# Hybrid attention and retention encoder layer on 8 cores: last projection in half visits, interleaved with attention, retention and out-projection

## The chip, the cores and the metric

One Trainium2 chip, all 8 cores, one launch. Each core owns 768 tokens (6 tiles of 128) of one of two sequences: cores 0 to 5 the sample of 4096 tokens, cores 6 and 7 the prompt of 1024. There is no traffic between cores; each computes for itself what it needs of the other tokens. The metric is the device time of the slowest core in microseconds.

## The reference, cut to what matters

All in float32. A group A of 8 heads of 64 does neighbourhood attention over a grid of 64 columns, with windows of 8 rows by 16 columns; a group B of 4 heads of 128 does bidirectional retention in chunks of 128.

```
mod = silu(c) @ w_ada + b_ada -> shift, scale, gate
h   = rms_norm(x) * (1 + scale) + shift
qa, ka, va, ga, qr, kr, vr, gr = split(h @ w_in)          # 8 x 512 columns
qa, ka = rms_norm per head;  na = softmax(qa ka + rpb, window) va * silu(ga)
qr, kr = rotary(qr), rotary(kr)
fwd, bwd = retention_chunkwise(...)                        # o_intra + o_cross, a state per direction
ret = rms_norm(fwd + bwd) * silu(gr)
y   = x + gate * (concat(na, ret) @ w_out)
```

## The kernel before, in words

**Precision.** Projections keep float32 accuracy by splitting: x into x_hi (ScalarE copy, rounded) and x_lo (GpSimd difference), weights into w_hi (ScalarE) and w_lo (VectorE). A product over 1024 inputs and 512 outputs is 8 blocks of 3 matmuls (hi hi, hi lo, lo hi) of 128x512.

**Visits.** The projection runs in 54 visits, one tile of tokens each, two halves of 512 columns (n = 0, 1) per visit, in four groups with two of the eight 512-column weight blocks each: A (visits 0 to 31, retention keys and values of all tokens), B (32 to 41, attention keys and values of 10 tiles), C (42 to 47, attention queries and gate of the 6 own tiles) and D (D0 = 48 to 53, retention queries and gate). The memory of the weights is reused: blocks of C stand in w_hi[0], w_hi[1], those of D in w_hi[2], w_hi[3].

**Retention** of tile n (the six own tiles, in reverse order) is done between the D visits: rotate on VectorE, transposes of queries and keys (turn_retention, L1439 and L1444), scores (L1453), the forward state (L1459), the backward state (L1463), and the values within the chunk (L1471); ScalarE and VectorE scale and add the parts (begin_part L820, cross_part L1171, next_backward L1182, finish_part L1189); part is stored to part_d.

**Attention** follows when all visits are done. A unit is 4 rows by 32 columns of queries (128), there are 6. For each of the 8 heads: score (L1485, 480 keys), add_bias (VectorE L1202, adds what GpSimd's mask_table L700 has put into `biased`, with the minimum), exponentiate (ScalarE L846), turn_probs (L1540, four transposes), take_probs (ScalarE L856 for even heads, VectorE L1271 for odd ones), and for each pair value (L1554, 16 matmuls). At the end of a unit take_out (L862), turn_out (L1563), invert, scale_unit (L1285). All keys (kT, 5 MB) and both tables of biases lie in SBUF; queries (1 MB a unit, in two copies of 64 partitions) and values come by unit. The result goes through HBM (na_d) from units to tiles. In the last two units ScalarE and VectorE split w_out (L927, L1328).

**Out-projection** by tile: gate product on GpSimd (L711), square (L870), mean (L1291, L1294), power (GpSimd L714), o_mix (L1302), turn_mix (L1572), o_high (L876), o_low (L1310), project_out (L1597), finish (L1344, L1346) and the store of y.

**Order.** Every engine has its own queue, worked strictly in order and written out by hand; semaphores say when a buffer is free or full. SP issues all the loads and stores of this part, in the order of its own loop, and a wait of SP holds all that is behind it. Before the change TensorE's loop of the attention stage is:

```
for j in (2 * p, 2 * p + 1):
    turn_probs(j)
    if j + 3 < STEPS:
        score(j + 3)
```

and that of the visits sets half visits of 24 matmuls with no gap among the matmuls of one half.

## Time and profile before

| | |
|---|---|
| runs | 905.44, 900.34, 898.92 us; median 900.34 |
| the profiled execution | span of the slowest core 898.5 us (its time outside the span is not listed apart from this; the cores span 889.0 to 898.5) |
| TensorE busy | 833.0 us, 93% |
| VectorE, ScalarE, GpSimd busy | 517.6, 304.8, 267.5 us |
| DMA | 153.18 MB, mean 170 GB/s, queue 1 at 56.8% of 16 engines |
| chain that ended last | PE 69%, DMA 16%, issue 5%, DVE 5%, SPq 2% |

Times are from the first instruction of the span. PE is TensorE's matmul, PEld its weight load, DVE VectorE, ACT ScalarE, POOL GpSimd, SP the engine that issues DMAs; L12 is line 12 of the kernel before. Matmuls overlap, so a busy TensorE need not be at its peak: the distance from start to start tells the rate. PEclk is the granted clock of TensorE as a share of full speed, in tenths in the slices:

```profile
PE   0798999999999999999999999999998678698998
PEclk9999999999999999999999999999999789899999
```

### The profile page before, as it was taken

The numbers are of one execution on the slowest core, as the hardware profiler recorded it, in microseconds if no ns is written. First come the engines' busy times: TensorE is split into PE (matmuls) and PEld (weight loads), VectorE is DVE, ScalarE is ACT, GpSimd is POOL, SyncE is SP. The second block draws the span as 40 slices with busy tenths as digits, with TensorE's granted clock in tenths as the row PEclk, the third lists the DMA queues.
The fourth block names the chain that finished last, engine by engine and source line by source line (L and its number), as shares of the span: only waits on it lengthen the run. The fifth ranks groups of instructions, "written<-read, shape, count | busy, mean of one in ns | idle before, by whom it ended". The sixth has DMA issues, their size and how long they took to land.

```text
span 898.5 us, 11964 instructions; the slowest of 8 cores (889.0 to 898.5 us)
## 1 busy us (share of the span) xinstructions
PE 833.0 (93%) x4268; PEld 689.2 (77%) x4268; DVE 517.6 (58%) x929; ACT 304.8 (34%) x603; POOL 267.5 (30%) x179
## 2 busy tenths in 40 slices
PE   0798999999999999999999999999998678698998
PEld 0687878887888888888888887887887566577786
DVE  5896375343655654653258845885654544686553
ACT  0523322322333333453223323443312244764110
POOL 1222243231322222221233333442311244552220
PEclk9999999999999999999999999999999789899999
DMA  8994936965322322342674448645564879973651
GB/s 252 337 207 146 294 124 137 220 201 171 127 103 103 102 101 99 139 162 104 190 215 121 122 122 247 191 113 151 186 223 172 248 187 242 248 169 101 212 173 56
DMA packets 82330, 153.18 MB, mean 170 GB/s; under 512 B 28511, under 2 KB 45663, under 8 KB 78047
## 3 DMA queue, kind: packets, MB, share of 16 engines
q1 hardware_dynamic: 80984, 152.34, 56.8%
q8 instruction: 34, 0.56, 0.3%
q10 hardware_dynamic: 1287, 0.08, 0.1%
q14 instruction: 25, 0.20, 0.1%
HBM read 124.03 MB, written 32.29 MB: 174 GB/s over the span
## 4 chain that ended last, share of the span: by engine, by line
PE 69%; DMA 16%; issue 5%; DVE 5%; SPq 2%; ACT 1%; POOL 1%; DVEq 0%; ACTq 0%; POOLq 0%
PE bank L1393 53%; PE bank L1597 5%; DMA q_block<-q_d 5%; PE bank L1398 3%; DMA part_d<-part 3%; DMA ada<-in_ada 2%; DMA xT<-in_xT 2%; DMA x_tok<-in_x 2%; DMA w_raw<-in_w_out 2%; PE bank L1485 2%; PE bank L1554 1%; PE bank L1540 1%; SPq L340 1%; PE bank L1430 1%; DVE bias L1013 1%
## 5 line engine op out<-in xcount | busy, mean ns | idle before, releaser
L1393 PE MATMUL bank<-w_hi,x_hi 128*128 128x512 f32 x864 | 347.4, 402 | 5.3 <-DVE w_lo L999 5.0
L1393 PE MATMUL bank<-w_hi,x_lo 128*128 128x512 f32 x864 | 339.3, 393 | 0.0
L1393 PE MATMUL bank<-w_lo,x_hi 128*128 128x512 f32 x864 | 339.0, 392 | 0.0
L650 POOL TENSOR_TENSOR x_lo<-xT,x_hi 128x1024 fp32r<-128x1024 f32 x54 | 131.8, 2440 | 361.1 <-ACT x_hi L731 361.1
L1393 PEld LDWEIGHTS bank<-w_hi,x_hi 128*128 128x128 f32 x864 | 164.1, 190 | 40.7 <-POOL x_lo L650 5.0
L1393 PEld LDWEIGHTS bank<-w_lo,x_hi 128*128 128x128 f32 x864 | 163.9, 190 | 34.3 <-issue 2.2
L1393 PEld LDWEIGHTS bank<-w_hi,x_lo 128*128 128x128 f32 x864 | 163.6, 189 | 34.6
L1069 DVE SCALAR_TENSOR_TENSOR y<-bank,x_rstd,bias 128x512 f32<-128x512 f32 x108 | 80.5, 747 | 92.1 <-PE bank L1393 81.8
L731 ACT ACTIVATE x_hi<-xT 128x1024 fp32r<-128x1024 f32 x54 | 57.2, 1059 | 109.4 <-PE bank L1393 66.2
L757 ACT ACTIVATE k_dec<-k_rot,expo 128x128 f32<-128x128 f32 x104 | 33.3, 391 | 153.3 <-DVE k_rot L1091 148.9
L700 POOL TENSOR_TENSOR biased<-table,row_mask 128x480 f32<-128x480 f32 x48 | 49.0, 1028 | 50.7 <-ACT probs L846 40.1
L660 POOL TENSOR_TENSOR stat<-stat,minus_half 128x8 f32<-128x8 f32 x16 | 30.6, 1912 | 101.6 <-DVE stat L1125 101.6
L999 DVE SCALAR_TENSOR_TENSOR w_lo<-w_raw,mod,w_hi 128x512 fp32r<-128x512 f32 x48 | 51.6, 1108 | 2.2 <-ACT w_hi L745 0.5
L1202 DVE CUSTOM_DVE_ANT_0 biased<-bank,biased 128x480 f32<-128x480 f32 x48 | 30.7, 654 | 30.6 <-PE bank L1485 30.4
L1485 PE MATMUL bank<-kT,q_block 128*128 128x480 f32 x96 | 35.4, 457 | 13.1 <-DMA q_block<-q_d 13.1
L1013 DVE SCALAR_TENSOR_TENSOR bias<-w_raw,mod,bias 128x512 f32<-128x512 f32 x42 | 46.1, 1099 | 0.9
L846 ACT ACTIVATE probs<-biased,neg_max 128x480 f32<-128x480 f32 x48 | 33.2, 693 | 26.6 <-DVE neg_max L1202 26.3
L1033 DVE TENSOR_SCALAR x_sum<-x_sum 128x1 f32<-128x1 f32 x32 | 4.8, 153 | 64.9 <-ACT x_tok L735 64.9
L1597 PE MATMUL bank<-w_hi,m_hi 128*128 128x512 f32 x96 | 37.9, 394 | 0.0
L1597 PE MATMUL bank<-w_hi,m_lo 128*128 128x512 f32 x96 | 37.4, 390 | 0.0
L1597 PE MATMUL bank<-w_lo,m_hi 128*128 128x512 f32 x96 | 37.4, 389 | 0.0
L655 POOL TENSOR_TENSOR x_rstd<-x_sum,minus_half 128x1 f32<-128x1 f32 x32 | 31.9, 998 | 17.5 <-DVE x_sum L1033 17.5
(136 smaller groups left out, 938.7 us busy)
## 6 DMA issues: line engine op xcount, KB each, us to landing
xT<-in_xT SPq DMA_DIRECT2D x54, 512.0 KB, 4.0
x_tok<-in_x SPq DMA_DIRECT2D x32, 512.0 KB, 4.6
w_raw<-in_w_in SPq DMA_DIRECT2D x12, 1024.0 KB, 9.1
ada<-in_ada SPq DMA_DIRECT2D x9, 1024.0 KB, 13.5
q_block<-q_d SPq DMA_DIRECT2D x12, 512.0 KB, 11.7
v_strip<-v_d SPq DMA_DIRECT2D x6, 960.0 KB, 10.0
kT_d<-head_parts SPq DMA_DIRECT2D x40, 128.0 KB, 2.6
kT<-kT_d SPq DMA_DIRECT2D x4, 1280.0 KB, 9.0
```

Source lines behind the costliest of these rows:

```text
L650: nc.gpsimd.tensor_tensor(x_lo[:, v % 2], xT[:, v % 2], x_hi[:, v % 2].bitcast(F32), ALU.subtract).then_inc(lo_made, 1)
L655: nc.gpsimd.tensor_tensor(x_rstd[:, v:v + 1], x_sum[:, v:v + 1], minus_half[:, 0:1], ALU.pow).then_inc(rstd_made, 1)
L700: nc.gpsimd.tensor_tensor(rows(biased[j % 4][:]), rows(tables[u % 2][:, h]), row_mask[:, u // KINDS].unsqueeze(2).to_broadcast([P, KR, KC] ...
L731: nc.scalar.activation(x_hi[:, v % 2], xT[:, v % 2], ACT.Copy).then_inc(hi_made, 1)
L757: last = nc.scalar.activation(k_dec[:, v % 2, head(h)], k_rot[:, v % 2, head(h)], ACT.Copy, scale=decay_w[:, h, v:v + 1])
L846: nc.scalar.activation(probs[:, j % 4], biased[j % 4][:], ACT.Exp, scale=-1.0, bias=neg_max[:, j % 4:j % 4 + 1], accum_out=sums[:, j // NH ...
L999: V.scalar_tensor_tensor(out=w_lo[b % 4][:, k], in0=raw[:, k], scalar=mod[:, 0, k:k + 1], in1=w_hi[b % 4][:, k].bitcast(F32), op0=ALU.mult ...
L1013: V.scalar_tensor_tensor(out=acc, in0=raw[:, k], scalar=mod[:, 1, k:k + 1], in1=acc, op0=ALU.mult, op1=ALU.add).then_inc(w_shifted, 1)
L1069: V.scalar_tensor_tensor(out=(y1 if n else y0)[:, v % 2], in0=proj_bank(v, n)[:], scalar=x_rstd[:, slot(v):slot(v) + 1], in1=bias[:, b % 4 ...
L1393: last = T.matmul(to, x[:, par, k], wt[b % 4][:, k], start=(k == 0 and j == 0), stop=(k == KB - 1 and j == 2))
L1485: last = T.matmul(bank[j % 4][:, 0:KEYS], q_block[u % 2][:, p, h], keys[:, r0:r0 + KR, c0:c0 + KC], start=(p == 0), stop=(p == 1))
L1597: last = T.matmul(bank[2 * par + n][:], m[:, par, k], wt[2 + n][:, k], start=(k == 0 and j == 0), stop=(k == KB - 1 and j == 2))
```

## The change

Up to visit 47 all stays but for small things: the gate of group C is stored by units in two DMAs. From visit 48 on the order of every engine is new.

- The D visits are cut into 12 **half visits** e (first all n = 0 of the six tiles, then all n = 1, in banks 0 and 1), and the tile's xT is loaded, copied and subtracted again for the second. A half is 8 **blocks** of 3 matmuls. The output halves (u, n) are 8 blocks each as well; 192 blocks in all.
- 27 **turns** t take 5 to 7 blocks each (BLOCKS_IN) and set between them one **step** of attention (two heads of a unit, 24 steps): scores of step t - 1, transposed probabilities and values of step t - 2, transposed output of step t - 3. Tile n of retention has its first part in the turn behind the one that ends half visit n (RET_IN: turns 2, 3, 4, 6, 7, 8) and the rest in the next. w_out is split in turns 10, 11, 17 and 18, four pieces each; the mix of unit u is made in turns 13, 14, 18, 20, 25, 26 and turned in the next. After the turns come 32 blocks of output with turn_mix(5) behind the first 8.
- kT is loaded for a pair of heads and a strip of 12 key rows (12 loads), the table for a pair of heads and a kind (24 loads), queries and values by step (2 DMAs of 128 KB and one of 240 KB in rows of 512 bytes). take_probs of the first head is VectorE's, of the second ScalarE's; both use bank 6. The scores use banks 4 and 5, the output bank 7, retention banks 2 and 3.
- The output of attention stays in SBUF (na_out, one of four a unit); na_d is gone. Out-projection goes by units of 4 rows by 32 columns, so part_d, ag_d and rg_d are stored and x is read in this order, and the host puts y back.

```diff
-STEPS = UNITS * NH
 PAIRS = NH // 2
+STEPS = UNITS * PAIRS
 A0, B0, C0, D0 = 0, SLOTS, SLOTS + len(REGION), SLOTS + len(REGION) + OWN
-VISITS = D0 + OWN
+HALVES = 2 * OWN
+BLOCKS_IN = [6] * 16 + [6, 6, 6, 7, 7] + [5, 5, 5, 5, 6, 6]
+TURNS = len(BLOCKS_IN)
+BLOCKS_BY = list(accumulate(BLOCKS_IN, initial=0))
+OUT_ORDER = [(0, 0), (1, 0), (0, 1), (1, 1)] + [(u, n) for u in range(2, UNITS) for n in range(2)]
+MIX_IN = {13: 0, 14: 1, 18: 2, 20: 3, 25: 4, 26: 5}
+RESIDUAL_IN = {17: [0, 1], 21: [2], 22: [3], 26: [4]}
+W_OUT_IN = {10: 0, 11: 4, 17: 8, 18: 12}
...
+RET_IN = {t + 1: e for t in range(TURNS) for e in ended(t) if e < OWN}
...
+    def load_queries(s):
+        i, p, k = step(s)
+        at_least(sp, scored, 2 * (s - 1))
+        if s % (PAIRS * KINDS) == 0:
+            for stored in heads_stored:
+                sp.wait_ge(stored, 64 * len(REGION) // 2 + 128 * (i + 1))
+        for copy in (slice(0, NHD), slice(NHD, P)):
+            sp.dma_start(q_step[s % 2][copy].bitcast(F32).rearrange("d a h t -> d a (h t)"),
+                         q_d[:, :, i * KINDS + k, 2 * p:2 * p + 2].rearrange("a d h t -> d a (h t)")
+                         ).then_inc(q_in[s % 2], 16)
...
+    store_heads(D0 - 2)
+    sp.wait_ge(projected, 2 * D0)
+    load_table(0)
+    load_kT(0)
+    load_xT(D0 + 2)
+    load_queries(0)
+    load_trig(D0 + 1)
+    load_forward(0)
+    load_backward(0)
+    sp.wait_ge(aff0, D0)
+    sp.dma_start(ret_gain[:], a["ret_gain"].partition_broadcast(P)).then_inc(ret_gain_in, 16)
+    store_y1(D0 - 1)
+    for t in range(TURNS):
+        if t == 1:
+            store_heads(D0 - 1)
+        if t + 1 < STEPS:
+            load_table(t + 1)
+            if (t + 1) % KINDS == 0:
+                load_kT((t + 1) // KINDS)
+        for e in ended(t - 1):
+            if e + 3 < HALVES:
+                load_xT(D0 + e + 3)
+        if t == 8:
+            load_w_out(0)
+        if t == 16:
+            load_w_out(1)
+        if t in RET_IN and RET_IN[t] > 0:
+            load_own_values(RET_IN[t])
+            load_forward(RET_IN[t])
+        if t + 1 in RET_IN and RET_IN[t + 1] > 0:
+            load_keys(RET_IN[t + 1])
+        if t - 1 in RET_IN and RET_IN[t - 1] > 0:
+            load_backward(RET_IN[t - 1])
+        if t + 1 < STEPS:
+            load_queries(t + 1)
+        for e in ended(t - 1):
+            if e + 2 < OWN:
+                load_trig(D0 + e + 2)
+        if t - 1 in RET_IN:
+            store_part(RET_IN[t - 1])
+        for e in ended(t - 2):
+            if e >= OWN:
+                store_y1(D0 + e)
+        if t < STEPS:
+            load_values(t)
+        for u in RESIDUAL_IN.get(t, ()):
+            load_residual(u)
+        if t + 1 in MIX_IN:
+            load_parts(MIX_IN[t + 1])
+        for f in out_ended(t - 1):
+            store_y(f)
...
+    for t in range(TURNS):
+        for e in ended(t - 1):
+            if e + 2 < HALVES:
+                low(D0 + e + 2)
+        if t < STEPS:
+            mask_table(2 * t)
+            mask_table(2 * t + 1)
+        for e in ended(t - 1):
+            if e >= OWN:
+                gain(e - OWN)
+        if t in MIX_IN:
+            o_power(MIX_IN[t])
+            gate_unit(MIX_IN[t])
...
+    for t in range(1, TURNS):
+        for e in ended(t - 1):
+            if e + 2 < HALVES:
+                high(D0 + e + 2)
+        if t - 1 in RET_IN:
+            begin_part(RET_IN[t - 1])
+        for e in ended(t - 1):
+            if e >= OWN:
+                gate_silu(D0 + e)
+        if t - 1 < STEPS:
+            exponentiate(2 * (t - 1))
+        if 0 <= t - 2 < STEPS:
+            take_probs(t - 2)
+        if t in RET_IN:
+            take_turned(RET_IN[t])
+        if t - 1 in MIX_IN:
+            o_high(MIX_IN[t - 1])
+        if t - 1 < STEPS:
+            exponentiate(2 * (t - 1) + 1)
+        if t in W_OUT_IN:
+            for p in range(4):
+                w_out_high(W_OUT_IN[t] + p)
+        if t in MIX_IN:
+            o_square(MIX_IN[t])
+        if 0 <= t - 2 < STEPS:
+            take_out(t - 2)
+    o_high(UNITS - 1)
...
+    for t in range(1, TURNS):
+        if t - 1 in RET_IN:
+            weigh(RET_IN[t - 1])
+        for e in ended(t - 1):
+            affine_half(e)
+        for f in out_ended(t - 1):
+            finish(f)
+        if 0 <= t - 3 < STEPS:
+            scale_out(t - 3)
+        if 0 <= t - 2 < STEPS:
+            take_probs(t - 2)
+        for e in ended(t - 1):
+            if e < OWN:
+                rotate(D0 + e)
+        if t - 1 in RET_IN:
+            cross_part(RET_IN[t - 1])
+        if t - 1 < STEPS:
+            add_bias(2 * (t - 1))
+        if t - 1 in RET_IN:
+            finish_part(RET_IN[t - 1])
+        if t - 1 < STEPS:
+            add_bias(2 * (t - 1) + 1)
+        if t - 1 in RET_IN and RET_IN[t - 1] + 1 < OWN:
+            next_backward(RET_IN[t - 1])
+        if 0 <= t - 2 < STEPS:
+            invert(t - 2)
+        if t in W_OUT_IN:
+            for p in range(4):
+                w_out_low(W_OUT_IN[t] + p)
+        if t in MIX_IN:
+            o_mean(MIX_IN[t])
+            o_mix(MIX_IN[t])
+        if t - 1 in MIX_IN:
+            o_low(MIX_IN[t - 1])
+    finish(7)
+    o_low(UNITS - 1)
+    for f in range(8, HALVES):
+        finish(f)
...
-    for p in range(STEPS // 2):
-        for j in (2 * p, 2 * p + 1):
-            turn_probs(j)
-            if j + 3 < STEPS:
-                score(j + 3)
-        if p == STEPS // 2 - 1:
-            turn_mix(0)
-        if p > 0:
-            value(p - 1)
-        if p % PAIRS == 2 and p > PAIRS:
-            turn_out(p // PAIRS - 1)
-    value(STEPS // 2 - 1)
-    turn_out(UNITS - 1)
...
+    for t in range(TURNS):
+        c = BLOCKS_BY[t]
+        blocks(c, c + 1)
+        if 0 <= t - 3 < STEPS:
+            turn_out(t - 3)
+        blocks(c + 1, c + 2)
+        if 0 <= t - 2 < STEPS:
+            turn_probs(2 * (t - 2))
+        if t - 1 in RET_IN:
+            cross_backward(RET_IN[t - 1])
+        blocks(c + 2, c + 3)
+        if 0 <= t - 1 < STEPS:
+            score(2 * (t - 1))
+        if t - 1 in RET_IN:
+            intra(RET_IN[t - 1])
+        blocks(c + 3, c + 4)
         if t == 0:
+            turn_heads(D0 - 1)
+        if 0 <= t - 2 < STEPS:
+            turn_probs(2 * (t - 2) + 1)
+        if t in RET_IN:
+            turn_queries(RET_IN[t])
+        if t - 1 in MIX_IN:
+            turn_mix(MIX_IN[t - 1])
+        blocks(c + 4, c + 5)
+        if t == 0:
+            sum_bias(6)
+        if 0 <= t - 1 < STEPS:
+            score(2 * (t - 1) + 1)
+        if t in RET_IN:
+            turn_keys(RET_IN[t])
+        blocks(c + 5, BLOCKS_BY[t + 1])
+        if t == 0:
+            sum_bias(7)
+        if 0 <= t - 2 < STEPS:
+            value(t - 2)
+        if t in RET_IN:
+            score_retention(RET_IN[t])
+            cross_forward(RET_IN[t])
+    c = BLOCKS_BY[TURNS]
+    blocks(c, c + KB)
+    turn_mix(UNITS - 1)
+    blocks(c + KB, 2 * KB * HALVES)
```

Here ended(t) gives the half visits whose last block is in turn t, out_ended(t) the output halves; blocks(a, b) runs blocks a to b - 1, of project_half(e, k) below 96 and of project_out(f, k) above. project_out waits at its first block for m_lo_made of its unit, and score(j) for add_bias(j - 2). o_high(1) waits for the end of all half visits.

## Rows read from the trace of the kernel before

**Rows 1.** Cores: span and mean granted clock.
```profile
core 3: 898.5 us, clock 0.977
```
**Rows 2.** Chain that ended last: start us, us, what; D visits, attention, output.
```profile
607.62 10.94 PE bank L1393 x48
...
618.99 0.86 PE bank L1379 x2
...
639.76 0.89 PE bank L1463 x8
640.65 5.46 PE bank L1393 x24
...
647.00 0.44 PE bank L1439 x4
...
797.97 1.02 PE bank L1554 x16
798.99 0.58 PE bank L1540 x4
...
853.76 0.87 PE bank L1572 x8
```
**Rows 3.** Stages: busy us by engine (instructions), PEclk, DMA share, GB/s.
```profile
705.00:820.00 115.00, 90.83 (x750) 72.32 (x751) 70.31 (x169) 66.11 (x156) 54.17 (x52) 0.87 0.84 211
...
613.10:898.50 285.40, 251.73 (x1569) 207.40 (x1567) 154.79 (x327) 98.81 (x216) 83.82 (x73) 0.94 0.64 184
```
**Rows 4.** TensorE's waits: line, released by, us in total, times, longest.
```profile
PE bank L1485 <- DMA q_block<-q_d: 13.1, 5, 6.5
```
**Rows 5.** Timeline of SP's issues: start us, us, what; D's start and the end.
```profile
614.81 0.59 SPq L325 DMA_DIRECT2D xT<-in_xT  x1
...
896.00 0.33 SPq L628 DMA_DIRECT2D y<-y_out  x1
```
**Rows 6.** Timeline of GpSimd and VectorE, retention (us in brackets: idle before, releaser).
```profile
641.97 2.40 POOL L650 TENSOR_TENSOR x_lo<-xT,x_hi 128x1024 fp32r<-128x1024 f32 x1 [8.47 <-ACT x_hi L731]
...
644.32 1.34 POOL L683 TENSOR_TENSOR y<-y,ret_gain 128x512 f32<-128x512 f32 x1
...
642.08 4.25 DVE L1182 SCALAR_TENSOR_TENSOR b_state<-b_state,expo,kvb_in 128x128 f32<-128x128 f32 x4
```
**Rows 7.** Timeline of VectorE, making a mix.
```profile
813.10 0.68 DVE L1291 TENSOR_REDUCE o_stat<-squared 128x4 f32<-128x512 f32 x1
...
825.92 1.14 DVE L1302 SCALAR_TENSOR_TENSOR mix<-part_in,o_stat,rg_in 128x128 f32<-128x128 f32 x4 [1.12 <-POOL o_stat L714]
830.77 1.29 DVE L1310 TENSOR_TENSOR m_lo<-bank,m_hi 128x512 fp32r<-128x512 f32 x2 [3.71 <-ACT m_hi L876]
```
**Rows 8.** Timeline of ScalarE: weight pieces, a table load, exp, square.
```profile
602.80 2.55 ACT L745 ACTIVATE w_hi<-w_raw,mod 128x512 fp32r<-128x512 f32 x4
...
629.73 1.28 ACT L802 ACT_TABLE_LOAD   x1
631.03 0.63 ACT L802 ACTIVATE y<-y 128x512 f32<-128x512 f32 x1
...
810.67 0.69 ACT L846 ACTIVATE probs<-biased,neg_max 128x480 f32<-128x480 f32 x1 [0.61 <-DVE neg_max L1202]
...
812.36 0.62 ACT L870 ACTIVATE squared<-part_in 128x512 f32<-128x512 f32 x1
```
**Rows 9.** GpSimd: timeline of a mix, and the mask additions' group (page, part 5).
```profile
814.07 1.01 POOL L714 TENSOR_TENSOR o_stat<-o_stat,minus_half 128x4 f32<-128x4 f32 x1 [2.87 <-DVE o_stat L1294]
815.05 1.27 POOL L711 TENSOR_TENSOR mix<-na_in,ag_in 128x512 f32<-128x512 f32 x1
...
L700 POOL TENSOR_TENSOR biased<-table,row_mask 128x480 f32<-128x480 f32 x48 | 49.0, 1028 | 50.7 <-ACT probs L846 40.1
```
**Rows 10.** Stretches with mostly tables, then mostly queries in flight; columns of rows 3.
```profile
715.00:720.00 5.00, 3.52 (x11) 3.10 (x12) 2.00 (x6) 0.79 (x2) 0.00 (x0) 0.50 1.07 407
...
730.00:735.00 5.00, 2.45 (x19) 2.15 (x20) 0.63 (x3) 0.79 (x2) 1.65 (x2) 0.72 1.03 195
```

More of the change, by code:

```diff
@@ new lines, in o_mix, with o_low @@
+            def o_mix(u):
+                par = u % 2
+                dve.wait_ge(o_rstd, u + 1)
+                dve.wait_ge(o_gated, u + 1)
+                for h in range(RH):
+                    last = V.scalar_tensor_tensor(out=mix[:, par, HALF + h * RHD:HALF + (h + 1) * RHD], in0=part_in[par][:, head(h)],
+                                                  scalar=o_stat[:, 2, h:h + 1], in1=rg_in[par][:, head(h)], op0=ALU.mult, op1=ALU.mult)
+                last.then_inc(mixed, 1)
+            def o_low(u):
+                dve.wait_ge(m_hi_made, u + 1)
+                for j in range(2):
+                    last = V.tensor_tensor(m_lo[u % 2][:, 4 * j:4 * j + 4].rearrange("p k t -> p (k t)"), bank[2 + j][:],
+                                           m_hi[u % 2][:, 4 * j:4 * j + 4].rearrange("p k t -> p (k t)").bitcast(F32), ALU.subtract)
+                last.then_inc(m_lo_made, 1)
@@ L1348, in _ @@
-            for t in range(OWN):
-                if t + 1 < OWN:
-                    o_mean(t + 1)
-                    o_mix(t + 1)
-                    o_low(t + 1)
-                finish(t)
+            dve.wait_ge(h_turned, D0 - B0)
+            make_within()
+            for t in range(1, TURNS):
[32 more added lines that the diff above has]
+                    o_low(MIX_IN[t - 1])
@@ new lines, in project_out @@
+            def project_out(f, k):
+                u, n = OUT_ORDER[f]
+                if k == 0:
+                    pe.wait_ge(m_lo_made, u + 1)
+                    if f < 2:
+                        pe.wait_ge(aff1, D0 + OWN)
+                    else:
+                        pe.wait_ge(o_scaled, f - 1)
+                if u == 0:
+                    pe.wait_ge(w_out_lo, n * KB + k + 1)
+                for j, (m, wt) in enumerate(((m_hi, w_hi), (m_hi, w_lo), (m_lo, w_hi))):
+                    last = T.matmul(bank[f % 2][:], m[u % 2][:, k], wt[2 + n][:, k], start=(k == 0 and j == 0),
+                                    stop=(k == KB - 1 and j == 2))
+                if k == KB - 1:
+                    last.then_inc(o_projected, 1)
@@ L1442, in turn_retention, with blocks, turn_queries @@
+            def blocks(first, end):
+                for c in range(first, end):
+                    if c < KB * HALVES:
+                        project_half(c // KB, c % KB)
+                    else:
+                        project_out(c // KB - HALVES, c % KB)
+            def turn_queries(n):
+                pe.wait_ge(rotated, B0 + n + 1)
                 at_least(pe, part_crossed, n)
                 for h in range(RH):
-                    last = T.transpose(bank[6][:, head(h)], rk_in[n % 2][:, head(h)], ident[:])
+                    last = T.transpose(bank[2][:, head(h)], k_rot[:, n % 2, head(h)], ident[:])
+                last.then_inc(q_turned, 1)
@@ new lines, in turn_out, with turn_mix @@
+            def turn_out(s):
+                pe.wait_ge(out_taken, s + 1)
+                T.transpose(bank[7][:, P:2 * P], out_T[:], ident[:]).then_inc(out_turned, 1)
+            def turn_mix(u):
+                pe.wait_ge(mixed, u + 1)
+                at_least(pe, m_lo_made, u)
+                if u == 0:
+                    pe.wait_ge(part_made, OWN)
+                for k in range(KB):
+                    last = T.transpose(bank[2 + k // 4][:, k % 4 * P:(k % 4 + 1) * P], mix[:, u % 2, k * P:(k + 1) * P], ident[:])
+                last.then_inc(mix_turned, 1)
@@ L1687, in join @@
         ends = starts[1:] + [tokens // P]
[L1688 removed]
+        tiles = [got[c]["y"].reshape(STRIPS, KINDS, 2, 2, STRIP_COLS, D).transpose(0, 2, 3, 1, 4, 5).reshape(OWN, P, D) for c in cores]
+        parts = [tile[:e - s].reshape(-1, D) for tile, s, e in zip(tiles, starts, ends)]
         return np.concatenate(parts)[None]
```

815 lines of the change are left out of this document (349 added, 466 removed).

## The prediction

> **What bounds the kernel now.** I read the cores first, then stages, then the chain of waits, then single engines around the places that the change touches. The slowest core spans 898.5 us at a clock of 0.977 [rows 1]. The three runs have a median of 900.34, so 1.8 us lie outside this span; I add them at the end. Up to visit 48 (D0) TensorE is packed. The last projection starts 5.46 us into the piece of 48 matmuls at 607.62, so at 613.1 [rows 2]. From there to the end are 285.4 us, with the clock at 0.94 and the DMA engines busy for 0.64 [rows 3]. In the attention stage (705 to 820) TensorE is busy for 90.8 of 115 us at a clock of 0.87, DMA for 0.84: it waits for queries, five times and 13.1 us in all, and loses clock in and after the idle time [rows 3, 4].
>
> **Floor of the new tail.** The change keeps TensorE's matmuls from 613.1 on and orders them anew. Prices in [rows 2]: a half visit of 24 matmuls 5.46; 24 of them (12 D halves, 12 output halves) 131.0. Two bias sums at 0.86 and one head transpose of four at 0.44: 2.2. Retention, per tile four groups at 0.89 and two transposes of four at 0.44: 4.44, six times 26.6. An attention step of two heads: 0.58 + 0.44 transposes, two scores at about 0.44 (the price of the transposes beside them), values 1.02, so 2.92, 24 times 70.1. Output transposes, one a step, a quarter of 0.58: 3.5. Mix transposes six at 0.87: 5.2. Sum 238.6. The end, from the last matmul at about 894.5 to the span's end, stays: 4.0 (its store is issued at 896.00 [rows 5]). Floor 242.6; so 285.4 - 242.6 = 42.8 us are idle or slow clock now, and that is all that can be won. Saved for nothing beside this: na_d's stores and loads. Added for nothing as long as TensorE is the bound: six more loads of xT, six more x_hi on ScalarE and x_lo at 2.40 on GpSimd [rows 6], more issues on SP.
>
> **What the interleaving puts back.** A plain turn is 6 blocks (24 matmuls are 8 blocks, so 0.68 each), one step and a transpose: 4.1 + 2.9 = 7.0. I follow each engine's written order through it. T is a turn's end; its second score ends at T - 1.7, ahead of a block and the values.
>
> *Ordinary turns:* add_bias 0.7 (as wide as the 0.68 pass of [rows 7]), exp 0.69 with 0.1 of its accumulator read not overlapped [rows 8] end at T - 0.15, then take_out, a copy of 128 columns where o_square's 512 take 0.62 [rows 8]; I take 0.4: T + 0.25. The next turn wants it at T + 0.68. Covered; if a block were missing it would not be, and turns 21 to 24 with 5 blocks have none after the second score: 0.25 each, **1.0**.
>
> *Splitting w_out (turns 10, 11, 17, 18):* four w_hi pieces stand ahead of take_out on ScalarE. A piece is as wide as o_square, 0.62 less 0.1 that neighbours overlap, so 2.1 for four (four scaled ones took 2.55 [rows 8], the upper end). take_out ends at T + 2.4, turn_out wants it at T + 0.68, and turn_out is second in TensorE's queue with all blocks behind it: 1.8 each in 10, 11 and 17, **5.4**.
>
> *Mix of a unit (turns 13, 14, 18, 20):* after exp at T - 0.15 come o_square 0.62 [rows 8], the reduction 0.68 and a small scaling 0.2 [rows 7], power 1.01 and then gate_unit 1.27 on GpSimd [rows 9], o_mix 1.14 [rows 7]. With hand-overs of 0.1 that ends at T + 4.9. VectorE works in order, so the next turn's affine_half (0.7) or finish (two passes, 1.4), scale_out (0.2) and take_probs (0.7) come behind it. Take_probs ends at T + 6.5 or 7.2, while turn_probs of the second head wants the bank at 0.68 + 0.15 + 0.68 + 0.44 + 0.68 + 0.44 + 0.68 = T + 3.7. So 2.8 in turns 14 and 15, **5.6**; 3.5 less the seventh block 0.7 behind turn 20, **2.8**; turn 18 has the w_out pieces ahead of it as well, 2.1 and 3.5: **5.6**. o_high(1) in turn 15 waits for the end of all half visits and holds exp, **0.7**. turn_mix(4) in turn 26 waits **0.5**.
>
> *The tail:* in turn 26 VectorE has o_mean(5) and o_mix(5) written ahead of o_low(4), and the first block behind the turns needs o_low(4). turn_mix(4) ends 4.0 into the turn; o_high 1.1 (two passes such as o_square), o_square 0.6, mean 0.9, power 1.1, gate 1.35, mix 1.1, o_low 1.29 [rows 7 to 9] end at 11.4; TensorE is there after 5.6: **5.8**.
>
> *The start:* SP waits for visit 47's projection and then loads a table, kT, an xT and the queries, 2.06 MB, issued from 614.8. Such loads moved 407 GB/s with the tables and 195 with queries [rows 10]: 0.26 MB at 195 and 1.8 at 407 are 5.8 us, 2 more for issue and 2 for landing: 623.6. score(0) wants them after turn 0 (with head transposes and bias sums 6.3) and three blocks, at 621.5: **2.1**. Landings of such loads were late before by 13.1 us in five waits [rows 4].
>
> *Retention turns (2, 3, 4, 6, 7, 8):* rotate is four VectorE passes, about 2.2, with both operands in SBUF, now in the turn where GpSimd runs x_lo (2.40) and two mask additions. The trace shows what that does: four small b_state pieces at 642.08 took 4.25, until both x_lo (641.97) and the next GpSimd operation (644.32) were over [rows 6]. GpSimd goes straight on, so one pass slips in per operation. Rotate could run from 2.7 to 4.9 of its turn; with x_lo until 4.0 and two masks of 1.03 [rows 9] behind it, it ends at 7.9 in turns 2 and 6, 3.0 later. In the other four ScalarE is free earlier for high, x_lo ends at 2.5 and rotate at 6.3, 1.4 later. turn_queries, add_bias and part sums follow it in VectorE's order: 2.7 twice and 0.9 four times, **9.0**.
>
> The Trainium skill (SBUF — State Buffer, section "Who interferes with whom") calls this an exclusive lock of a port pair that VectorE and GpSimd share, held for a whole instruction. By that rule the blocked pieces are no accident of one place; what it does at its full price is rival C.
>
> ScalarE now alternates silu and exp in six turns, so 12 table loads at 1.28 [rows 8]. In such a turn take_out, high, a load, silu and a load end at T + 4.6, exp at 5.4 and take_probs at 5.9, where the values want it: nothing. The Trainium skill (ScalarE: Activation LUTs, "What ACT_TABLE_LOAD costs") adds a drain of about 1.4 us to each switch; here the silu began at 631.03, as the load that began at 629.73 [rows 8] ended, so the sum stays without it; with it some 2 us a turn would come on top.
>
> Sum: 1.0 + 5.4 + 5.6 + 2.8 + 5.6 + 0.7 + 0.5 + 5.8 + 2.1 + 9.0 = 38.5. 42.8 - 38.5 = 4.3 won: a span of 894.2, with 1.8 outside it **896.0**. One per cent (9 us) is what a measurement of this kernel can tell.
>
> **Unknowns, bounded.** Switching between block and step 150 times: nothing to 0.05 each (48 matmuls in 10.94 against 24 in 5.46 is 0.02 [rows 2]), up to 7. Waits counted above may share slack: down to half. DMA: rival B.
>
> **Rivals.**
> A, *the cover holds* (0.35): waits at turn ends shrink because the side engines run ahead more than their order suggests; only start and tail (7.9) stay for certain, of the other 30.6 half or none. 42.8 - 7.9 - 15.3 = 19.6 won, or 34.9: 881 or 865. For it: VectorE was busy for 154.8 and ScalarE for 98.8 of 285 us [rows 3]. Against it: each wait above is a written order, not a load.
> B, *DMA becomes the bound* (0.13), slower. Queries now come in 1 KB pieces and values in 512 byte pieces, 11,520 of these; tables are loaded 24 times by pairs of heads, kT 12 times: 21 MB instead of 9. A turn moves 0.51 MB of queries and values, 0.88 of kT and table, 0.39 of xT. At 195 and 407 GB/s [rows 10] that is 2.6 + 3.1 = 5.7 us, under 7.0. Were a small piece as dear as a large one, at least half the rate: 5.2 + 3.1 = 8.3, 1.3 over in 15 turns, 20 us: 916. It decides when the queue's work passes 7.0 a turn, above 0.97 busy from turn 9 on.
> C, *the lock at its full price* (0.11), slower: not only rotate but the y additions, w_lo, b_state and mix passes meet a mask addition each turn. A b_state group lost 3 us to two GpSimd operations in [rows 6], so 1.5 to each. Twelve further meetings on the path that sets the end, of the more than 40 groups of such passes, are 18 us: 914. For it: in a turn x_lo and two masks now share 7 us with VectorE's passes. Against it: in most turns the masks are done before the passes with two SBUF operands begin.
> Mine, within 1%: 0.41.
>
> **Numbers.** Predicted 896. B and C reach 916, A 865; for 8 in 10 I take 870 to 917 and leave out full cover and B with C together. The forecast's own range, half the waits shared on one side, switches on the other, is 883 to 907. Faster by over 1%: A, 0.35. Within: mine, 0.41. Slower: B and C, 0.24.
>
> **What would show it.** Span from D0's first block to the end near 281 us. TensorE's clock 0.98 or more after 613. Its wait in turn_probs for VectorE's probs_T copy, 2 to 4 us behind each mix; on out_T 1.8 behind each group of w_out pieces; one of about 6 on m_lo at the first output block after the turns. DMA share near 0.75. Rotate passes of 1 to 2 us instead of 0.69. The forecast falls if the waits behind mix are under 1 us (A), or if queries, values or tables release TensorE for more than 10 us in turns 9 to 23 (B).

## The result and the profile after

The changed kernel takes **988.87 us** (987.72 to 989.06, four runs), the kernel before 901.41 in the same comparison: a ratio of 1.097, 95% interval 1.0933 to 1.1006. That is 87.5 us slower, where 896 (870 to 917) was predicted. The prediction was wrong in its number, its range and its sign. The profiled execution took 987.72 us and spans 985.9, so 1.8 lie outside the span, as before the change. Excluded from comparisons here are executions in which one half of the chip ran disturbed.

The stretch from the first half visit to the end, as in the second row of [rows 3], columns as there (us, then busy us and instructions of PE, PEld, DVE, ACT, POOL, then clock, DMA share, GB/s), of the kernel after:

```profile
613.10:985.90 372.80, 278.84 (x1565) 221.67 (x1563) 158.25 (x363) 119.89 (x250) 96.93 (x78) 0.87 0.53 173
```

It grew from 285.4 to 372.8 us. TensorE is busy for 278.84 of it instead of 251.73, 27.1 us more for the same matmuls. The mean granted clock is 0.87, not 0.94; scaled by these two, 251.7 us become 272.0, so an estimated 20 of the 27 go with the clock, and the rest is not traced. TensorE is idle for 94.0 instead of 33.7: 60.3 us more. VectorE is busy for 3.5 us more, GpSimd for 13.1 and ScalarE for 21.1, but none of them for more than 43% of the stretch, and the DMA engines' share fell to 0.53. So no engine and no transfer rate bounds the stretch; waits between them do, and the clock is lower where there are more of them, lowest in the middle:

```profile
780.00:900.00 120.00, 75.99 (x405) 59.53 (x405) 46.66 (x101) 39.45 (x77) 31.59 (x29) 0.80 0.47 154
```

The clock's two levels are 1.2 and 2.4 GHz; 0.80 is a mean of both over a stretch in which TensorE is busy for 76 of 120 us.

I measured every turn from the end of one step's values to the end of the next's, read from TensorE's timeline (a turn's number is that of the prediction). Turns 10, 13 and 17 take 7.3 us, turn 20 with its seventh block 8.0, and turns 22 to 25 take 6.4 to 6.6, close to the forecast of 7.0, 7.7 and 6.3 to 6.6. The others don't. Below, in us, are these lengths on the slowest core of the kernel after and of six experiments; "start" is from 613.1 to the end of turn 2. The start and turn 3 differ from core to core: on the eight cores of the kernel after they are 24.6 to 32.9 and 12.6 to 18.3, so nothing is read from them below. Turn 14 is 21.8 to 23.5 on all eight.

```
turn            start   3    4    5    6    7    8    9    11   12   14   15   16   17   18   19   21
after            29.7 18.3 17.5 16.7 12.6 12.7 18.4 16.7 12.3 10.5 23.1 14.7 19.4  7.3 22.2 16.4 13.9
two parts        34.4 16.1 12.5 10.9 15.4 12.6 12.5 18.2 12.9 10.2 24.1 14.4 19.7  7.3 20.2 18.0 14.3
SP's order       32.7 15.7 19.2 16.8 12.9 12.6 17.4 16.2 12.1 11.2 16.7 14.7  9.5  7.3 14.8 18.8 12.9
three together   35.3 13.9 12.5 11.9 16.2 12.6 13.2 18.6 11.1 13.1 16.3 13.8  9.6  7.3 13.1 18.8 13.7
+ ScalarE issues 31.6 17.3 13.7 12.6 13.7 13.6 13.6 14.8 10.1 10.9 17.3 14.2  9.6 13.6  7.9 19.4 14.8
+ mix later      32.8 13.7 12.9 11.0 16.1 12.6 12.5 18.4 12.1 11.5 14.6  9.1  9.6  7.3 15.4 13.2  8.0
+ both           34.3 16.9 12.5 10.9 14.8 13.0 12.5 17.7 10.5 11.5 14.6  9.5 11.1 10.2  8.6 13.7 10.0
```

(The last three rows are the kernel of the row "three together" with one more change, or with both.)

What they waited for is in the waits of the kernel after (engine, line, what released it: us in total, times, longest):

```profile
POOL biased L713 <- DMA table<-table_d: 35.0, 5, 12.4
ACT part L855 <- DMA part_d<-part: 31.5, 4, 8.6
PE bank L1605 <- DVE probs_T L1269: 30.5, 6, 10.6
PE bank L1575 <- ACT part L855: 19.8, 5, 4.2
DVE y L1126 <- DMA rg_d<-y: 11.1, 2, 7.7
DVE y_out L1327 <- DMA x_in<-in_x_units: 10.9, 1, 10.9
ACT squared L908 <- DMA rg_in<-rg_d: 6.2, 1, 6.2
PE bank L1524 <- DVE m_lo L1313: 6.0, 1, 6.0
```

and in SP's own:

```profile
SPq L493 <- PE bank L1591: 151.1, 19, 14.8
```

Most of these are for a short transfer or for what stands behind one, and L493 is load_queries: in the middle of its turn SP stands for TensorE to score, and all it has to issue behind this is late.

The retention turns show the first pattern. The chain of the kernel after (start us, us, what):

```profile
661.50 8.18 DMA part_d<-part
...
679.66 7.83 DMA part_d<-part
...
720.59 8.26 DMA part_d<-part
...
738.74 8.90 DMA part_d<-part
```

part is one buffer: begin_part of a tile waits until the store of the tile before has landed. SP's and ScalarE's timelines (start us, us, line, what; in brackets the idle time ahead and what ended it):

```profile
659.02 1.23 SPq L493 DMA_DIRECT2D q_step<-q_d  x2
...
660.93 1.10 SPq L528 DMA_DIRECT2D part_d<-part  x2
```

```profile
669.76 1.14 ACT L855 ACTIVATE part<-bank,expo 128x128 f32<-128x128 f32 x4 [7.35 <-DMA part_d<-part]
```

The store is issued behind the queries at 660.93, its landing frees ScalarE at 669.76, and TensorE's intra then waits for ScalarE (3.86 us here). Note that this wait is as old as the kernel: the chain of before had three such pieces in its last projection, which the prediction did not read. The first is below; the others began at 667.83 and 685.73 and took 8.93 and 8.95. The pieces start 18.5 and 17.9 us apart there, and 18.2 and 18.2 apart in each pair above: the loop through the one buffer takes as long as before. What changed is what TensorE has to do beside it. Before, it was busy for 88.3 of 91.9 us, in the row below; after, for 94.8 of the 118.0 us from 642 to 760.

```profile
649.33 9.58 DMA part_d<-part
```

```profile
613.10:705.00 91.90, 88.32 (x467) 74.95 (x466) 49.29 (x90) 23.42 (x44) 19.39 (x12) 0.98 0.56 188
```

Before, a visit gave a tile two halves' worth of blocks to hide it. Now a turn has six blocks.

Turn 14 shows the second pattern. SP issues the store of rg behind the queries, and the load of rg_in must wait for that store to land; then the square of the mix, ScalarE's out_T behind it and TensorE's turn_out come late:

```profile
784.01 1.29 SPq L493 DMA_DIRECT2D q_step<-q_d  x2
785.34 1.09 SPq L413 DMA_DIRECT2D rg_d<-y  x2
...
794.98 0.42 SPq L546 DMA_DIRECT2D rg_in<-rg_d  x1
```

```profile
799.01 0.63 ACT L908 ACTIVATE squared<-part_in 128x512 f32<-128x512 f32 x1 [6.21 <-DMA rg_in<-rg_d]
```

```profile
799.86 0.47 PE L1623 MATMUL bank<-ident,out_T 128*128 128x128 f32 x1 [5.97 <-ACT out_T L895]
```

### The profile page after: what moved, and what is told of

Its sections match the earlier page's. It is cut to its first block, busy times and chain, and to the rows that moved or that the text cites. A ratio compares the mean times of both kernels' runs of the same rounds, so it can differ in the third digit from the quotient of the medians.

```text
span 985.9 us, 12241 instructions; the slowest of 8 cores (975.0 to 985.9 us)
## 1 busy us (share of the span) xinstructions
PE 859.7 (87%) x4268; PEld 703.2 (71%) x4268; DVE 522.2 (53%) x965; ACT 326.6 (33%) x637; POOL 280.5 (28%) x185
## 4 chain that ended last, share of the span: by engine, by line
PE 59%; issue 13%; DMA 13%; DVE 6%; SPq 5%; POOL 2%; ACT 2%; POOLq 0%; DVEq 0%; ACTq 0%
PE bank L1452 44%; PE bank L1524 4%; DMA part_d<-part 3%; DMA xT<-in_xT 3%; PE bank L1457 3%; PE bank L1508 2%; DMA ada<-in_ada 2%; DMA x_tok<-in_x 2%; SPq L493 1%; PE bank L1605 1%; SPq L430 1%; DMA f_in<-f_d 1%; DVE mix L1306 1%; PE bank L1575 1%; DMA rg_d<-y 1%
## 5 line engine op out<-in xcount | busy, mean ns | idle before, releaser
L1452 PE MATMUL bank<-w_hi,x_hi 128*128 128x512 f32 x768 | 307.5, 400 | 5.9 <-DVE w_lo L1040 4.8
L675 POOL TENSOR_TENSOR x_lo<-xT,x_hi 128x1024 fp32r<-128x1024 f32 x60 | 146.3, 2438 | 385.5 <-ACT x_hi L766 384.7
L1452 PEld LDWEIGHTS bank<-w_hi,x_hi 128*128 128x128 f32 x768 | 145.2, 189 | 37.1 <-POOL x_lo L675 6.1
L1452 PEld LDWEIGHTS bank<-w_hi,x_lo 128*128 128x128 f32 x768 | 144.8, 189 | 30.7
L1452 PEld LDWEIGHTS bank<-w_lo,x_hi 128*128 128x128 f32 x768 | 145.2, 189 | 30.1 <-issue 1.7
L1110 DVE SCALAR_TENSOR_TENSOR y<-bank,x_rstd,bias 128x512 f32<-128x512 f32 x96 | 71.5, 747 | 78.8 <-PE bank L1452 73.3
L766 ACT ACTIVATE x_hi<-xT 128x1024 fp32r<-128x1024 f32 x60 | 63.4, 1056 | 119.9 <-PE bank L1452 67.0
L713 POOL TENSOR_TENSOR biased<-table,row_mask 128x480 f32<-128x480 f32 x48 | 49.2, 1040 | 86.2 <-ACT probs L880 51.2
L1605 PE MATMUL bank<-ident,probs 128*120 128x128 f32 x192 | 33.9, 307 | 30.5 <-DVE probs_T L1269 30.5
L1524 PE MATMUL bank<-w_hi,m_hi 128*128 128x512 f32 x96 | 44.8, 466 | 16.0 <-issue 10.0
L1605 PEld LDWEIGHTS bank<-ident,probs 128*120 128x120 f32 x192 | 26.8, 155 | 39.8 <-issue 34.3
L1508 PE MATMUL bank<-w_hi,x_hi 128*128 128x512 f32 x96 | 49.4, 515 | 1.6 <-POOL x_lo L675 1.6
```

The lines of the kernel that those rows point to most:

```text
L675: nc.gpsimd.tensor_tensor(x_lo[:, v % 2], xT[:, v % 2], x_hi[:, v % 2].bitcast(F32), ALU.subtract).then_inc(lo_made, 1)
L713: nc.gpsimd.tensor_tensor(rows(biased[j % 4][:]), rows(table[s % 2][:, h]), row_mask[:, step(s)[0]].unsqueeze(2).to_broadcast([P, KR, KC]) ...
L766: nc.scalar.activation(x_hi[:, v % 2], xT[:, v % 2], ACT.Copy).then_inc(hi_made, 1)
L1110: V.scalar_tensor_tensor(out=(y1 if n else y0)[:, v % 2], in0=proj_bank(v, n)[:], scalar=x_rstd[:, slot(v):slot(v) + 1], in1=bias[:, b % 4 ...
L1452: last = T.matmul(to, x[:, par, k], wt[b % 4][:, k], start=(k == 0 and j == 0), stop=(k == KB - 1 and j == 2))
L1508: last = T.matmul(to, x[:, par, k], wt[2 + n][:, k], start=(k == 0 and j == 0), stop=(k == KB - 1 and j == 2))
```

## The experiments

The first four say which of three waits holds how much. They were compared with runs of the kernel before on their own chip (median 903.70), the last four on another (901.29); where the two sets meet, or meet the kernel after, the ratios to before are what can be compared. Differences in us below are of medians. Those from the kernel after go across two comparisons, and for the first set the ratio's interval alone is 1.1 to 1.2% to either side, or 10 us.

### part in two buffers

```
-        part, b_state1 = ...
+        parts = [part, nc.alloc_sbuf_tensor_at("part_b", ..., offset=bias_at + HALF * 4)]
-                at_least(act, part_stored, 32 * n)
+                at_least(act, part_stored[n % 2], 32 * (n // 2))
```

> The changed kernel with two buffers for the retention part sum (the second in bias memory that is free by then), so that begin_part of a tile waits for the store of the last tile but one. Theory L (late transfers): the one part buffer is stored by SP at the end of a turn, lands about 8 us later, and ScalarE, in order, stands in begin_part (31.5 us in 4 waits on ScalarE, about 33 us of the chain that ended last). Then turns 3, 4, 5, 8 and 9 fall from 16 to 18 us towards 11 and the time falls by 22 to 32 us, to 957 to 967. Rival O (written order of the side engines and their lock holds the turns anyway): the wait moves to VectorE's rotate and the sums, under 10 us won, above 979.

Measured: 979.22 us in one run, some 10 less than after (12 by the ratio, 1.084 against 1.097). In the profile the wait for part_d is gone, and turns 4, 5 and 8 came from 16.7 to 18.4 us down to 12.5, 10.9 and 12.5, as theory L had them; turns 6 and 9 became 2.8 and 1.5 us longer. In the place of the wait another appeared that had stood behind it, in the waits of this kernel:

```profile
DVE b_state L1244 <- DMA kvb_in<-kvb_d: 15.9, 4, 8.3
```

So the retention wait is real, and part of what it held is now held by kvb_in, also loaded late and into one buffer. The time does not bear theory L out: it expected 22 to 32 us, and the 9.7 measured are what rival O allowed (under 10, above 979). One run counts here, so the size is rough; the turns are read from a profile and don't rest on it.

### SP's order

rg_d's stores come first in SP's turn, the three inputs of a unit are loaded ahead of the queries, and the first two residuals ahead of the second w_out.

```
 for t in range(TURNS):
     if t == 1:
         store_heads(D0 - 1)
+    for e in ended(t - 2):
+        if e >= OWN:
+            store_y1(D0 + e)
...
+    if t + 1 in MIX_IN:
+        load_parts(MIX_IN[t + 1])
     if t + 1 < STEPS:
         load_queries(t + 1)
```

> The changed kernel with another order of SP alone: stores of gated retention (rg_d) first in a turn, loads of a unit's parts ahead of the next queries, the first two residual tiles ahead of the second half of w_out. Theory L: VectorE waits 11 us for these stores, ScalarE 6 for parts and SP 7 for their cause, VectorE 11 for x_in; with hand-overs 20 to 32 us are won, 957 to 969. Rival O: the mix turns 14, 15, 18, 19 and 21 (14 to 24 us each against 7) are long by the chain square, mean, power, gate, mix, which stands; under 12 us won.

Measured: 967.52 us, ratio 1.0705 (1.059 to 1.0819), 21 us less than after, and the interval lies apart from that of after (1.0933 to 1.1006). Theory L holds, near its lower end; rival O's under 12 us does not fit. Turn 14 fell from 23.1 to 16.7, turn 16 from 19.4 to 9.5, turn 18 from 22.2 to 14.8: 23.7 us in three turns. The waits of VectorE for rg_d (11.1 us) and x_in (10.9) and of ScalarE for rg_in (6.2) are gone from the waits of this kernel. No instruction was taken away. The order of issue alone, with the DMA engines at 0.53 in the mean, is worth 2% of this kernel. Three moves were made at once; what each gave alone was not measured.

### o_low ahead of o_mean

```
+                if t - 1 in MIX_IN:
+                    o_low(MIX_IN[t - 1])
                 if t in MIX_IN:
                     o_mean(MIX_IN[t])
                     o_mix(MIX_IN[t])
-                if t - 1 in MIX_IN:
-                    o_low(MIX_IN[t - 1])
```

> The changed kernel with o_low written ahead of o_mean and o_mix on VectorE where both fall in one turn (14, 26). The prediction priced this place, the first output block behind the turns, at 5.8 us and the trace shows 6.0: 5 to 6 us less, 983 to 984. If the wait is only taken over by turn_mix(5): under 2 us.

Measured: 981.51 us, ratio 1.0859 (1.0743 to 1.0976), 7.4 less in the median; the interval overlaps that of after, so the times alone don't settle it. The profile does: the wait of 6.0 us for m_lo at L1524 is 1.1 in this kernel, and from the last step's values to the span's end are 34.2 us instead of 41.5. The two kernels before this one, which lack the edit, have 41.8 and 41.1 there, the one with all three 34.3. This is the tail's term of the sum (5.8), and it holds, somewhat larger.

### All three together

> The changed kernel with the three edits together. Theory L: the three gains add, 50 to 65 us, 924 to 939, still slower than before, since the mix chain and the splitting of w_out stay in the turns' path. Rival O: less than 25 us, above 963, the other waits taking over.

Measured: 949.65 us, ratio 1.0497 (1.0384 to 1.061). The three gains (10, 21, 7) add to 38 and 39 came; that lies between what theory L expected (50 to 65) and rival O (under 25), so they add, but each was smaller than thought. The kernel stays 46 us above before. Its largest waits for memory have other names now: GpSimd's for the table is 54.2 us in nine waits, TensorE's for probs_T 20.5 in five, VectorE's for kvb_in 18.9 in four.

### Queries and values issued by ScalarE

Is it still SP, standing at load_queries? Here ScalarE issues them, at points where their waits are already met.

```
                 if t - 1 < STEPS:
                     exponentiate(2 * (t - 1))
+                    load_values(t - 1)
...
                     exponentiate(2 * (t - 1) + 1)
+                if t + 1 < STEPS:
+                    load_queries(t + 1)
```

> The kernel with the three mendings (part twice, stores and loads re-ordered on SP, o_low ahead of o_mean; 949.7 us), and now load_queries and load_values issued by ACT, at points of its turn where what they wait for has already happened, so that SP no longer stands at them. Theory L (what is left is mostly SP standing, so that the table, f_in, kvb_in, w_out and stores behind it are late): 928 to 938 us; the wait of POOL for the table (54 us in sum) falls under 25, and turns 6 and 9 (16.1 and 19.1 us) come to 12 to 14. Theory O (what is left is the chain of waits between the engines within a turn): 945 to 953 us, the turns hardly change.

Measured: 948.82 us, ratio 1.0521 (1.0479 to 1.0562): the same as without. That is theory O's time (945 to 953), and theory L, which wanted 928 to 938 us, falls for what is left. SP is free of that wait and stands at others instead, 88.9 us at store_y's and 43.9 at the stores of rg_d; GpSimd's wait for the table is down from 54.2 us, not to the 25 expected, and the time is not down:

```profile
POOL biased L690 <- DMA table<-table_d: 35.0, 5, 16.2
```

Turns 6 and 9 did fall nearly as expected, to 13.7 and 14.8 us, but turn 17 rose by 6.3. The standing of SP at load_queries, 151 us in the kernel after and 104.7 in the one with three mendings, was thus no measure of its harm. That what was urgent behind it had already been moved ahead would explain this; it was not tried apart.

### The mix later

In the kernel with three mendings turn 13 ends with these values, at T = 786.9:

```profile
785.85 1.09 PE L1624 MATMUL bank<-probs_T,v_step 120*64 120x128 f32 x16
```

VectorE's timeline in turn 14 is

```profile
787.30 0.69 DVE L1303 TENSOR_REDUCE o_stat<-squared 128x4 f32<-128x512 f32 x1 [1.30 <-ACT squared L914]
788.02 0.17 DVE L1306 TENSOR_SCALAR o_stat<-o_stat 128x4 f32<-128x4 f32 x1
790.65 4.61 DVE L1313 SCALAR_TENSOR_TENSOR mix<-part_in,o_stat,rg_in 128x128 f32<-128x128 f32 x4 [2.46 <-POOL mix L734]
...
796.04 0.68 DVE L1276 COPY probs_T<-bank 120x512 f32<-120x512 f32 x1
```

beside GpSimd's

```profile
788.27 1.01 POOL L739 TENSOR_TENSOR o_stat<-o_stat,minus_half 128x4 f32<-128x4 f32 x1 [7.30 <-DVE o_stat L1306]
789.26 1.29 POOL L734 TENSOR_TENSOR mix<-na_out,ag_in 128x512 f32<-128x512 f32 x1
790.51 2.35 POOL L679 TENSOR_TENSOR x_lo<-xT,x_hi 128x1024 fp32r<-128x1024 f32 x1
792.81 2.03 POOL L717 TENSOR_TENSOR biased<-table,row_mask 128x480 f32<-128x480 f32 x2
```

and TensorE's

```profile
796.86 1.08 PE L1612 MATMUL bank<-ident,probs 128*120 128x128 f32 x4 [5.92 <-DVE probs_T L1276]
```

The chain of the prediction is all here, in its order and at its times up to the mix: the mix was to start at T + 3.8 and started at T + 3.7. It was to end at T + 4.9 and ended at T + 8.3, and all of the difference is the mix itself, 4.61 instead of 1.14, which runs while GpSimd goes through x_lo and the masks. The experiment takes the mix out of the way: o_mix between the two add_bias of the next turn, turn_mix behind the second score, o_high behind the second exponentiate.

```
                     add_bias(2 * (t - 1))
+                if t - 1 in MIX_IN:
+                    o_mix(MIX_IN[t - 1])
                 if t - 1 < STEPS:
                     add_bias(2 * (t - 1) + 1)
```

> The same kernel of 949.7 us with SP's order left, and the mix moved: o_mix stands on VectorE between the two add_bias of the turn after, turn_mix on TensorE behind the second score, o_high on ACT behind the second exponentiate. Theory M (in turns 14, 15, 19 and 21 VectorE stands at o_mix for POOL's power and gate, and holds the next turn's affine_half and probs_T): these four turns, 62.5 us in sum, come to 36 to 46, 926 to 936 us. Theory L (they are long because of the table and the inputs of the unit that land late): the four turns stay over 54 in sum, 943 to 950 us.

Measured: 933.24 us, ratio 1.0352 (1.0311 to 1.0393). The four turns come from 62.6 to 44.9 us, 17.7 less, at the upper end of what theory M gave (46). TensorE's waits for probs_T fell from 20.5 us in five to 4.0 in one. The median is 16.4 us lower, though on another chip, and the ratios' intervals still touch; the next run repeats the comparison on one chip. Theory M holds. The stretch in this kernel:

```profile
613.10:928.30 315.20, 264.05 (x1569) 209.76 (x1568) 157.27 (x363) 120.35 (x250) 96.97 (x79) 0.93 0.64 206
```

Against the kernel after it is idle for 51.2 us instead of 94.0 and busy for 264.0 instead of 278.8, at a clock of 0.93. The busy time is still 12.3 over before, the idle time 17.5.

> Both of the above in one kernel. If they are independent their gains add: 905 to 925 us, beside the 902 of the kernel before. If they cover each other (one wait hides behind the other), it comes no lower than the better of the two by more than 5 us.

Measured: 932.43 us, ratio 1.0351 (1.0316 to 1.0386). That is within 5 us of the better of the two, as the second case of the expectation has it, but not because one wait hides behind the other: one of the two gains is nothing. Against the kernel with ScalarE's issues, on the same chip, the mix is worth 1.7% again (1.0521 to 1.0351, intervals apart), and issuing from ScalarE nothing again. This kernel is the one that the last experiment is measured against.

### x_lo cut to an eighth

> The kernel with both, which leaves out seven eighths of x_lo in 14 of the last halves (POOL's operation of 2.4 us becomes one of about 0.4 us; the stale values stay). It prices POOL's long operation and VectorE's standing beside it. Theory C (the lock has its full price): 10 to 20 us less than the kernel with both. Theory of the cover (POOL and VectorE have the time beside TensorE's blocks): within 3 us of it; between them, the shares.

The edit, which leaves the values of seven eighths stale in the last ten x_lo (ten, not the 14 that the expectation names):

```
+ks = slice(0, 1 if v >= D0 + 2 else KB)
-tensor_tensor(x_lo[:, v % 2], xT[:, v % 2], ...)
+tensor_tensor(x_lo[:, v % 2, ks], xT[:, v % 2, ks], ...)
```

Measured: ratio 1.028 (1.0236 to 1.0324) against 1.0351 (1.0316 to 1.0386), which is 6.4 us at 901.29; the intervals just overlap, so the size is loose. Groups by operation and shape in the kernel with x_lo (busy us, mean ns | idle before):

```profile
L652 POOL TENSOR_TENSOR x_lo<-xT,x_hi 128x1024 fp32r<-128x1024 f32 x11 | 26.2, 2383 | 75.6 <-ACT x_hi L743 75.6
L1314 DVE SCALAR_TENSOR_TENSOR mix<-part_in,o_stat,rg_in 128x128 f32<-128x128 f32 x24 | 16.4, 741 | 3.3 <-POOL mix L707 3.3
L1151 DVE TENSOR_TENSOR rope_products<-y,trig 128x512 f32<-128x512 f32 x6 | 6.5, 1085 | 0.0
L1153 DVE TENSOR_TENSOR rope_products<-y,trig 128x256 f32<-128x256 f32 x6 | 5.7, 947 | 0.0
```

and in the one with an eighth of it:

```profile
L653 POOL TENSOR_TENSOR x_lo<-xT,x_hi 128x128 fp32r<-128x128 f32 x10 | 4.7, 469 | 77.5 <-ACT x_hi L744 77.5
L1315 DVE SCALAR_TENSOR_TENSOR mix<-part_in,o_stat,rg_in 128x128 f32<-128x128 f32 x24 | 11.6, 542 | 2.8 <-POOL mix L708 2.8
L1152 DVE TENSOR_TENSOR rope_products<-y,trig 128x512 f32<-128x512 f32 x6 | 4.3, 720 | 0.0
L1154 DVE TENSOR_TENSOR rope_products<-y,trig 128x256 f32<-128x256 f32 x6 | 2.5, 418 | 0.0
```

A mix piece lost 199 ns of 741, a rotation pass 365 of 1085 and 529 of 947, all for GpSimd's x_lo: these three groups are 10.2 us shorter (28.6 to 18.4). The result lies between both theories (10 to 20 us, and within 3): of 19.1 us of GpSimd's work taken away (ten of the eleven x_lo of the first row, from 2383 ns to 469), 6.4 reach the end. The masks remained, so this is not the lock's whole price. The Trainium skill (SBUF — State Buffer, "Who interferes with whom") says that a VectorE instruction with two inputs in SBUF contends with a GpSimd instruction that reads SBUF. All three groups are of this kind, and the trace agrees: their means are 199, 365 and 529 ns longer with the long x_lo beside them.

## Why the prediction was wrong

The step that failed first is the half sentence that costs the added issues on SP, the loads and their waits at nothing: "Added for nothing as long as TensorE is the bound". I followed the written order of TensorE, VectorE, ScalarE and GpSimd through a turn, but not SP's. Its turn had load_queries, with a wait for the score of the same turn, ahead of the stores of part and rg and the loads of a unit's inputs. What the runs showed in its place: TensorE was not the bound, and was idle for 94.0 us, much of it for transfers that SP issued late. Putting a few of these ahead gave 21 us back, and a second buffer for part some 10.

Its second miss is in the same place: the landing time of a short transfer. Rival B asked only whether the bytes fit into the turn (5.7 of 7.0 us). They do: the share is 0.53, queries released TensorE for 5.8 us in all, and B's own test, above 10, is not met (the tables released GpSimd, for 35.0 us, which the test did not ask). But part_d's store of 0.25 MB had 7.8 to 8.9 us from issue to landing in the chain, more than the plain turn of 7.3, with a mean share of 0.60 in that stage, and its wait is closed inside a turn. The row needed was there: three part_d pieces of 9 us in the chain of before.

By the terms of the sum:

- *Plain turns* (7.0): 7.3. The turns of five blocks, 6.3 with 0.25 more: 6.4 to 6.6. The floor of a turn was right to 0.3 us where no transfer or mix was in it; 0.3 in 27 turns are 8 us, what the prediction bounded at 7 for switching between blocks and steps and left out of the sum.
- *The mix* (2.8 each in 14 and 15, 5.6 in 19, 2.8 in 21): the mechanism was right, and TensorE waits for probs_T behind each mix as said. Of its 30.5 us in six waits, 17.8 in four are in these turns, where the sum had 14.0; the longest, 10.6 in turn 18, stands behind x_in, and 2.1 in turn 12 behind the store of rg. Moving the mix gave 17.7 us in these turns on top of the mended kernel; yet they still hold 44.9 us, against 29 for four plain ones. In the mended kernel's turn 14 it is the mix's own 4.61 in place of 1.14 that was mis-sized; in the changed one the late inputs (6.2 us for rg_in, 7.7 for rg_d's store) came on top. The row was there in part: before the change, a mix at 815.12 took 2.13 us beside GpSimd's gate product [rows 9], and the prediction took the one of 1.14.
- *The lock* (9.0, charged to rotation alone): rotation was long as said, 1085 and 947 ns where they are 720 and 418 without x_lo. But its four passes together took 3.3 us instead of 2.2, so 1.0 longer, where the sum had its end 3.0 and 1.4 later; what this cost at the turn's end was not measured apart. I charged the lock to six rotations and left the six mixes free; it is the mixes that stand where TensorE waits. Rival C named them and put twelve meetings at 1.5 us. It is not shown at this price: taking x_lo away gives 6.4.
- *The tail* (5.8): a wait of 6.0, and 7.3 less from the last values to the end without it.
- *w_out* (1.8 in each of 10, 11, 17): the four pieces took 2.17 us, where 2.1 was forecast, and the two waits of TensorE for out_T behind such pieces (turns 11 and 18) were 1.2 each. ScalarE's out_T held TensorE for 8.7 in four waits, but 6.0 of these behind the late square of a mix. Turns 11 and 12 are nonetheless 5.0 and 3.2 over a plain turn; in them VectorE waits 3.4 for the store of rg, and TensorE 2.1 for probs_T. The pieces were not tried alone, so their share stays open.
- *Retention turns* (11.4 and 1.5 of lock): 16.7 to 18.4 in turns 3, 4, 5, 8 and 9; with two parts 10.9 to 12.6 in turns 4, 5, 7 and 8, but 15.4 and 18.2 in turns 6 and 9. The forecast holds for four turns of the mended kernel, not for the changed one.
- *Table loads without a drain:* held. In the changed kernel silu starts where the load ends, and the next load follows (with the drain that the prediction names, two switches a turn would have added 2.8 us, not some 2):

```profile
768.84 1.28 ACT L837 ACT_TABLE_LOAD   x1
770.14 0.63 ACT L837 ACTIVATE y<-y 128x512 f32<-128x512 f32 x1
770.79 1.28 ACT L880 ACT_TABLE_LOAD   x1
```

- *The floor and the clock* (0.98 or more): the 42.8 us "that can be won" took the full clock for granted. It was 0.87 after. In the kernel with the mix later it was 0.93, with 51.2 us of idle time instead of 94.0, and the busy time was 14.8 us less. So 27.1 of the 87.4 us are busy time that came with 60.3 us of idle time, and the sum added only lengths of waits.

Of the 87 us, 39 went with the three mendings (43 by the ratios) and 15 to 16 with the mix. The remaining 32 are not settled. In the profiled executions they are 12.3 us of busy time and 17.5 idle in the stretch; the other 2 are the distance of these executions from the medians. Their candidates can be read, but were not tried. In the kernel with ScalarE's issues and the mix later the chain has

```profile
717.48 15.84 DMA f_in<-f_d
```

and SP's timeline ahead of it

```profile
714.80 0.56 SPq L512 DMA_DIRECT2D w_raw<-in_w_out  x1
...
717.48 0.33 SPq L478 DMA_DIRECT2D f_in<-f_d  x1
```

so 0.25 MB issued 2.7 us behind 2 MB took 15.84 us, in turn 9, which took 14.8 to 18.6 us in all kernels of the table. A load of kvb_in of 12.12 us, one of v_step of 11.98 and the start (29.7 to 35.3 on the slowest cores, where the prediction's terms add to about 24) are the others. Smaller pieces of w_out at the end of a turn, f_in and kvb_in in two buffers, and the eight stores of the last queries behind the tables would be next. Whether the order can then beat the kernel before, whose floor argument gives 858 (613.1 + 242.6 + 1.8), is open: no version run here did.

## What to carry to other kernels

A queue that only issues is an engine with a written order: walk it turn by turn like the others, and price each wait on it by what stands behind it, with the landing time (issue to landed, for 0.25 MB here 8 to 9 us in part_d's store and medians of 4.2 to 10.5 in the loads) and not by bytes over rate. When work is cut into shorter turns, list every wait that is closed inside one, above all those through single buffers, and look for pieces of the old chain that are longer than the new turn. Standing time of a queue alone says little: with 151 us at one line, moving a few urgent issues ahead gave 21 us, and taking what was left of that wait away afterwards gave nothing.
